# Ten weight blocks converted by DRAM-to-DRAM DMAs in quarters instead of through the weight slots

## What was changed

Six up blocks and four down blocks get their bf16 copy from DRAM-to-DRAM conversions, each in four DMAs of 32 partitions. They are issued by GpSimd behind the weight loads of the mixers: up blocks 0 and 1 over ten uses of pass 0, up blocks 2 to 5 over fourteen uses of pass 1, down blocks 4 to 7 over sixteen uses of pass 2. Until its copy is there, a block is still cast into its slot. Up blocks 6 and 7 are stored from their slots in pass 1, down blocks 0 to 3 in pass 2. By the tables there are 34 casts, 230 bf16 loads, 12 slot stores and 20 converted blocks, ten of them in quarters.

```diff
 BACKGROUND = {b: 0 for b in list(range(A0, A0 + 6)) + list(range(S30, S30 + 4))}
-STORED = {b: 0 for b in list(range(S30 + 4, A0)) + list(range(UP0, UP0 + 4))}
-STORED.update({b: 1 for b in range(UP0 + 4, DN0 + 4)})
-STORED.update({b: 2 for b in range(DN0 + 4, NBLK)})
+BACKGROUND.update({b: (b >= UP0 + 2) for b in range(UP0, UP0 + 6)})
+BACKGROUND.update({b: 2 for b in range(DN0 + 4, NBLK)})
+CONVERTED = {0: (range(UP0, UP0 + 2), 10), 1: (range(UP0 + 2, UP0 + 6), 14), 2: (range(DN0 + 4, NBLK), 16)}
+STORED = {b: 0 for b in range(S30 + 4, A0)}
+STORED.update({b: 1 for b in range(UP0 + 6, DN0)})
+STORED.update({b: 2 for b in range(DN0, DN0 + 4)})
...
+    def mixer_weights(i, n):
+        use_weights()
+        blocks, span = CONVERTED.get(i, ((), 1))
+        for k in range(4 * len(blocks)):
+            if k * span // (4 * len(blocks)) == n:
+                do("convert_part", blocks[k // 4], k % 4)
...
     def s1a(i, j):
         for w3 in range(3):
             if (3 * j + w3) % 4 == 0:
-                use_weights()
+                mixer_weights(i - 1, 10 + (3 * j + w3) // 4)
...
         for j in range(8):
-            use_weights()
+            mixer_weights(i, j)
             do("s3", i, j)
...
+            def convert_part(blk, part):
+                done, p = copied[blk][0], slice(32 * part, 32 * part + 32)
+                w.wait_ge(done, copy_from[blk])
+                e.dma_start(out=wbf[blk, p], in_=wblk[blk, p]).then_inc(done, 16)
```

More of the change, by code:

```diff
@@ L202, in walk @@
             do("x_again", i, e_)
-        use_weights()
+        mixer_weights(i, 8)
         do("mix_begin", i)
@@ L206, in walk @@
             if e_ == 4:
-                use_weights()
+                mixer_weights(i, 9)
             do("mix", i, e_)
@@ L423, in build_nc @@
             uses.append(q)
[L427 to L437, removed]
+        copied, copy_from = {}, {}
+        converted = sum([list(c[0]) for c in CONVERTED.values()], [])
+        for n, blk in enumerate([b for b in BACKGROUND if b not in converted] + converted):
+            copy_from[blk] = 16 * (n >= 10)
+            copied[blk] = copy_written[n % 10], copy_from[blk] + (64 if blk in converted else 16)
+        for n, blk in enumerate(STORED):
+            copy_from[blk] = 16 * (n // 8)
+            copied[blk] = copy_written[10 + n % 8], copy_from[blk] + 16
         banks, tA_ring, sq_ring = Ring(NBANK), Ring(4), Ring(2)
@@ L1185, in convert @@
             def convert(blk):
-                done, value = copied(blk)
-                w.wait_ge(done, value - 16)
-                e.dma_start(out=wbf[blk], in_=wblk[blk]).then_inc(done, 16)
+                e.dma_start(out=wbf[blk], in_=wblk[blk]).then_inc(copied[blk][0], 16)
+            def convert_part(blk, part):
+                done, p = copied[blk][0], slice(32 * part, 32 * part + 32)
+                w.wait_ge(done, copy_from[blk])
+                e.dma_start(out=wbf[blk, p], in_=wblk[blk, p]).then_inc(done, 16)
             def x_load_first(k):
@@ L1215, in load @@
                         if before.stored:
-                            w.wait_ge(*copied(before.blk))
+                            w.wait_ge(*copied[before.blk])
                     e.dma_start(out=wsl[q.slot][:], in_=wblk[q.blk]).then_inc(q.sem, 16)
@@ L1280, in half_center @@
                                 op=ALU.mult).then_inc(half_pool, 1)
-            walk(dict(prologue=prologue, convert=convert, x_load_first=x_load_first, x_load=x_load, x_again=x_again,
+            walk(dict(prologue=prologue, convert=convert, convert_part=convert_part,
+                      x_load_first=x_load_first, x_load=x_load, x_again=x_again,
                       weights_ahead=weights_ahead, use_weights=use_weights, lnc_center=lnc_center,
@@ L1339, in load @@
                         if before.stored:
-                            w.wait_ge(*copied(before.blk))
-                    w.wait_ge(*copied(q.blk))
+                            w.wait_ge(*copied[before.blk])
+                    w.wait_ge(*copied[q.blk])
                     e.dma_start(out=wsl[q.slot][:], in_=wbf[q.blk]).then_inc(q.sem, 16)
@@ L1353, in use_weights @@
                     w.wait_ge(q.sem, q.value)
-                    w.wait_ge(copied(q.blk)[0], copied(q.blk)[1] - 16)
-                    e.dma_start(out=wbf[q.blk], in_=wsl[q.slot][:]).then_inc(copied(q.blk)[0], 16)
+                    done = copied[q.blk][0]
+                    w.wait_ge(done, copy_from[q.blk])
+                    e.dma_start(out=wbf[q.blk], in_=wsl[q.slot][:]).then_inc(done, 16)
             def half_out(e_, hf):
```

## The program it belongs to

```python
p = x @ w_in        # split: B_a, C_a, v_a, val_b, gate_b, g_a, g_b
y_a = (B_a * conv3_causal(C_a * v_a)) @ w_out_a
y_b = silu(LN(conv31_causal(val_b * sigmoid(gate_b)) + bias)) @ w_out_b
mix = (sigmoid(g_a) * y_a + sigmoid(g_b) * y_b) @ w_o
x1 = LN(alpha * x + mix)
x2 = LN(alpha * x1 + relu(x1 @ w_up)**2 @ w_down)     # D = 1024, FF = 4096
```

## The kernel as it stood

| What | Before |
|---|---|
| Time, median of three runs | 2196.04 us (2195.95 to 2196.9) |
| The profiled execution: its time, span of its slowest core | 2199.04 us, 2197.5 us |
| TensorE busy | 2137.8 us (97%) |
| Casts `wsl<-wblk`: number, median from issue to landing | 38, 15.7 us |
| Loads `wsl<-wbf` | 226, 5.7 us |
| Slot stores `wbf<-wsl` | 22, 19.4 us |
| Conversions `wbf<-wblk` | 10, 25.0 us |

### One profiled run, no edit

How to read it: one execution, slowest core, us unless ns; L and a number is a source line. 1 busy time by engine, 2 the same in 40 slices (tenths; PEclk the granted TensorE clock), 3 DMA queues, 4 the chain that set the end, 5 groups by cost and what they waited for, 6 DMA issues and landing times.

```text
span 2197.5 us, 33837 instructions; the slowest of 8 cores (2182.9 to 2197.5 us)
## 1 busy us (share of the span) xinstructions
PE 2137.8 (97%) x11570; PEld 978.4 (45%) x11570; DVE 1068.7 (49%) x1453; ACT 908.1 (41%) x1442; POOL 645.8 (29%) x542
## 2 busy tenths in 40 slices
PE   6999999999999989999999999999999999999997
PEld 2444444434444434444444444444444444444456
DVE  2111363822356023733568547853686366753604
ACT  1111232454335614464335533563346334652473
POOL 1000040504424043504432234404450444130232
PEclk9999999999999999999999999999999999999999
DMA  9997759899767996667866556565657555545466
GB/s 151 140 148 141 195 148 215 215 202 177 219 216 164 214 224 207 200 188 166 252 214 191 174 193 214 179 186 181 202 172 214 184 178 185 177 149 180 148 217 204
DMA packets 114889, 413.40 MB, mean 188 GB/s; under 512 B 14624, under 2 KB 61984, under 8 KB 74784
## 3 DMA queue, kind: packets, MB, share of 16 engines
q1 hardware_dynamic: 90576, 310.49, 45.5%
q0 software_dynamic: 13776, 81.86, 22.4%
q10 hardware_dynamic: 10368, 18.88, 2.3%
HBM read 432.15 MB, written 58.79 MB: 223 GB/s over the span
## 4 chain that ended last, share of the span: by engine, by line
PE 78%; DMA 12%; DVE 4%; issue 2%; ACT 2%; POOL 1%; SPq 0%; ACTq 0%; DVEq 0%; POOLq 0%
PE ps L542 74%; DMA wbf<-wsl 6%; PE ps L590 4%; DMA wsl<-wblk 3%; DVE sgt L1025 1%; DMA h<-wblk 1%; ACT tA L849 1%; DMA u0d<-cvb 1%; DMA wsl<-wbf 1%; POOL u L1233 0%; POOL u L1230 0%; PE ps L600 0%; SPq L1323 0%; DVE cvb L1012 0%; DVE sgt L1021 0%
## 5 line engine op out<-in xcount | busy, mean ns | idle before, releaser
L542 PE MATMUL ps<-xbf,wsl 128*128 128x512 bf16 x2624 | 585.3, 380 | 5.4 <-DVE apre L1033 3.1
L542 PE MATMUL ps<-bx,wsl 128*128 128x512 bf16 x2560 | 572.5, 380 | 6.2 <-DMA wsl<-wblk 4.4
L542 PE MATMUL ps<-h,wsl 128*128 128x512 bf16 (+1 forms) x2752 | 550.3, 362 | 10.5 <-DMA wsl<-wblk 9.8
L542 PEld LDWEIGHTS ps<-h,wsl 128*128 128x128 bf16 x2752 | 270.5, 98 | 286.6 <-issue 21.0
L542 PEld LDWEIGHTS ps<-xbf,wsl 128*128 128x128 bf16 x2624 | 253.9, 98 | 316.7 <-issue 18.0
L542 PEld LDWEIGHTS ps<-bx,wsl 128*128 128x128 bf16 x2560 | 248.2, 98 | 316.9 <-issue 24.9
L542 PE MATMUL ps<-xbf,h 128*128 128x512 bf16 x1024 | 226.9, 383 | 18.5 <-DMA h<-wblk 18.5
L977 DVE SCALAR_TENSOR_TENSOR u<-un,cwn_s,u 128x512 f32<-128x512 bf16 x224 | 195.9, 874 | 40.3 <-ACT u L747 20.0
L1230 POOL TENSOR_TENSOR u<-u,mu 128x512 f32<-128x512 f32 x64 | 91.0, 1422 | 415.4 <-ACT mu L764 415.2
L849 ACT ACTIVATE tA<-ps 128x512 f32<-128x512 f32 x256 | 151.5, 592 | 119.8 <-PE ps L542 94.5
L1042 DVE TENSOR_TENSOR tA<-ps,tA 128x512 f32<-128x512 f32 x128 | 86.7, 688 | 211.9 <-PE ps L542 178.9
(11 more groups left out here) (101 smaller groups left out, 1661.5 us busy)
## 6 DMA issues: line engine op xcount, KB each, us to landing
wsl<-wbf SPq DMA_DIRECT2D x226, 1024.0 KB, 5.7
wsl<-wblk POOLq DMA_DIRECT2D x38, 1024.0 KB, 15.7
rep<-u0d SPq DMA_DIRECT2D x256, 135.0 KB, 4.0
wbf<-wsl SPq DMA_DIRECT2D x22, 1024.0 KB, 19.4
yblk<-res ACTq DMA_DIRECT2D x56, 256.0 KB, 5.5
xbf<-xblk POOLq DMA_DIRECT2D x13, 1024.0 KB, 12.9
wbf<-wblk POOLq DMA_DIRECT2D x10, 1024.0 KB, 25.0
xft<-xblk POOLq DMA_DIRECT2D x32, 256.0 KB, 7.1
```

What stands on the lines that cost most here:

```text
L542: m = e.matmul(out, lhsT=l, rhs=r, start=start and k == 0, stop=stop and k == len(pairs) - 1)
```

## Measured

The kernel now needs 0.74% more time.

The changed kernel is slower: 1.0074 times the time before, 95% interval 1.0045 to 1.0102. The profiled execution spans 2215.8 us on its slowest core (core 2), against 2197.5 us (core 6).

The account below looks back on a forecast made before the run. TensorE was taken to bound the kernel, busy 2137.8 of 2197.5 us. From 2196 us, minus 22 for waits and clock, plus 8 for pass 0 conversions, gave 2182 us, 8 times in 10 between 2168 and 2202.

Parts of the forecast that it names:

- both terms of the sum: Minus 22 us for TensorE's waits and clock, plus 8 us for two conversions added to pass 0.
- The gain: Fewer stores and casts in passes 0 and 1: nearly all 14.2 us of cast waits, about 8 us of clock; minus 22.
- the cost: Two conversions added to full pass 0: the 2.3 us wait before a bf16 load grows, about 8 us with clock.
- its way to slower: Pass 0 conversions delay slot stores and loads; TensorE waits some 30 us, kernel about 2204 us; slower had chance 0.16.
- The waits for casts: TensorE's five waits for weight casts, 14.2 us in all, were to go nearly entirely.
- In pass 1 there is room (share 0.69): In pass 1, DMA share 0.69 in 605:660, so four conversions should fit beside the mixers.
- The clock: TensorE's clock falls after waits: 4.7 us for two of six, estimated 10 us for all, about 8 to return.

## Looking back

### Why the prediction was wrong

**The main cause.** Two weight blocks converted beside the mixers of pass 0 cost more than the rest of the change saves. With everything else of the change kept and these two blocks stored from their slots as before, the kernel took 0.9971 times the time before (0.9958 to 0.9984); with them it took 1.0074 times (1.0045 to 1.0102), each against the kernel before on the same chip. The difference, 1.0%, is some 23 us. The two conversions alone, with nothing else changed, made it slower too: 1.0051 times (1.0030 to 1.0071), some 11 us. The parts don't add up to the whole, though: -0.3% and +0.5% make 0.2%, not 0.7%. The whole change has three runs that spread over 11 us; where the rest comes from stays open.

**The steps that failed: both terms of the sum.** The prediction took 22 us off for waits and clock and put 8 us on for the two conversions of pass 0, together -14 us; measured was +16 us. The gain was some 6 us instead of 22, and the cost some 23 us instead of 8 (11 us where the conversions stood alone). Each term makes about half of the miss.

**The cost: "the wait of 2.3 us that follows there should grow, by about 8 us with its clock".** The pass was right; the size and most of the waits were not. The waits for A0 blocks, to which the 2.3 us belong, grew to 6.5 us on the slowest core. More came where TensorE had not waited for weights before: 10.9 us for the cast of the second `w_o` block and 15.7 us for up block 1. That is 33.1 us of waits for weights in pass 0, where the slowest core before had 9.3 us, and the pass took 280.7 us instead of 254.5. The prediction named the chain of slot stores and some 30 us as its way to slower, with 2204 us, and gave slower a chance of 0.16; that way is in the main what happened, with a little more time lost than it said (2206.3 to 2217.4 us).

**Why the term was too small.** It priced two conversions as DMA time beside six stores and six casts in a stretch whose DMA engines were full, at a share of 0.98. But what TensorE feels there is how late a store lands, since a stored slot is refilled only then, and the lateness adds up: SyncE sends a store only after a load that waits for the store before. The first three stores took 26.3, 29.1 and 25.2 us instead of 13.4, 14.9 and 16.5. GpSimd waited 30.0 us instead of 17.2 for the slot of the second `w_o` block (TensorE: 10.9 us), and the loads of later blocks left late. The last of them, of up block 1, cost 15.7 us, and it shows what the prediction left out: with its copy ready, that block is no longer a cast issued by GpSimd, which had taken 15.3 us, but a bf16 load on SyncE's queue behind the stores, and beside four casts it took 40.4 us. With the eight quarters moved behind the last mixer cast the wait for the `w_o` block vanished, the third store took 38.6 us, and the time stayed at 2210.3 and 2217.5 us. With no slot stores in pass 0, the same conversions stood in the same places and the pass took 244.8 us (median over cores), less than the 254.2 us before. Conversions and stores cost when they meet. That run also took six stores out of the DMA engines and sent the load of up block 1 ahead of the casts, so how much of the loss is held slots, how much sheer DMA time and how much the new way of the up blocks stays open.

**The gain, "minus 22 us", was half right.** The waits for casts went as foretold: with the pass 0 conversions left out, the slowest core had none, against 14.2 us on that of before, and no core had one in pass 1. The kernel still gained only 0.29%, some 6 us, because other waits took their place: 8.1 us for bf16 loads on the slowest core instead of 2.3, and 13.3 us for the norm's statistics (next paragraph). So the clock, of which 8 us were to come back, gave little: 0.991 over the span of that core instead of 0.990. Passes 0 and 1 became 6.8 and 2.9 us shorter (medians over cores: 247.4 against 254.2, 247.5 against 250.4), and pass 2 became 1.7 us longer.

**"In pass 1 there is room (share 0.69)" was wrong.** A free share of the DMA engines is an average; it doesn't say when one transfer lands. With four conversions running in pass 1, the last two x tiles of the residual took 20.5 us to land instead of 7.8, and TensorE waited for the norm's statistics, 5.3 us in pass 1 and 8.0 us in pass 2 on the slowest core of the kernel without the pass 0 part. Before, no wait of that kind was over 0.5 us in these two passes. With the pass 0 conversions alone, those waits were not there either.

**The clock** went as foretold in kind: after waits TensorE ran slower for a while. On the slowest core the granted clock was 0.86 of 2.4 GHz on average between 390 and 480 us, where the kernel before had 0.98; eight matmuls behind a wait of 2.8 us took 3.57 us instead of 1.7, which is the lower level of 1.2 GHz. Pass 0 there was 42.0 us longer than an undisturbed pass of 238.7 us. Of that 33.1 us are waits, and the slow matmuls behind three of them make 7.1 us: 9.27 us for 32 instead of 6.9, 3.57 for 8 instead of 1.7, 11.61 for 40 instead of 8.7.

### What to carry to other kernels

When a buffer is refilled only after a store from it has landed, the landing time of that store is the number to watch; price added background transfers by what they do to it, in the very stretch, and not by the bytes or the mean share of the DMA engines. Transfers issued "beside" some work by an engine are paced only by what that engine waits for. A removal and an addition that act in different passes should be timed apart: here one half was worth 0.3% and the other cost 0.5% alone and 1% in company. And when a buffer's data gets a new source, look at what stands on the queue that the load moves to.

### What the runs showed of the hardware

Eight cores with one program fell apart when the DMA engines were full: pass 0 after took 256.2 us on one core and 280.7 us on another in the same execution, and since the slowest core sets the time, the spread counted more than the median (259.9 against 254.2 us before). The wait for up block 1, 15.7 us on the slowest core, was 1.1 us on the quickest; why the cores differ so stays open.

A bf16 load of 1 MB, 6.0 us at the median, took 40.4 and 45.5 us beside casts in GpSimd's queue, when the last quarter had landed; slot stores in the same stretch before had taken 36.7 us at the median. The quarters, over all passes, had landing times of 10.2 us at the median, against 22.6 us for a conversion in one piece, in another stage: a quarter of the bytes in nearly half of the time. In pass 0, on the slowest core, they took 13.2 to 26.7 us.
